# Block 2, layer 1: the division of the attention weights moved from VectorE to ScalarE

### What does this kernel compute?

```python
s_loc = jnp.where(m, s_loc, NEG_INF)                       # windowed_gqa; neighbourhood adds a bias
p = jax.nn.softmax(jnp.concatenate([s_loc, s_ctx, s_sink], axis=-1), axis=-1)
...
return (jnp.einsum('bkgqj,bjkd->bqkgd', p_loc, v_blk)
        + jnp.einsum('bkgqc,bckd->bqkgd', p_ctx, v_ctx))
```

### What was edited?

In layer 1 VectorE only inverts the sum and signals it on a new semaphore. ScalarE multiplies the weights of unit i-1 by the inverse (`divided`), as an activation with a scale from a tile, behind the exponential of unit i; the last unit's is placed ahead of the last two copies of turned weights. Layer 0's attention keeps the division on VectorE. One unused semaphore in the first block's HGRN part gives way to the shared step semaphore.

```diff
--- before.py
+++ after.py
@@ -1823,6 +1823,12 @@
                     kk = us[j]["keys"]
                     f(probsT(layer, j)[:, 0:kk], bank(turned + j % 2)[:, 0:kk], ACT.Copy).then_inc(sem("probsT_ready"), 1)
 
+                def divided(j):
+
+                    act.wait_ge(sem("probs_sum_inverted"), j + 1)
+                    pr = probs(layer, j)[:, 0:us[j]["keys"]]
+                    f(pr, pr, ACT.Copy, scale=stat[:, 12 + j % 4:13 + j % 4]).then_inc(sem("probs_ready"), 1)
+
                 for i in range(n + 2):
                     if i < n:
                         u = us[i]
@@ -1841,6 +1847,8 @@
                             w = 513 if u["kind"] == "window" else 512
                             f(pr[:, 0:w], scores_sb(i)[:, 0:w], ACT.Exp, bias=nm, accum_out=acc) \
                                 .then_inc(sem("probs_scaled_exp"), 1)
+                            if i:
+                                divided(i - 1)
                         else:
                             nth(act, "scores_ready")
                             act.wait_ge(sem("max_ready"), nth(act, "max_ready"))
@@ -1850,6 +1858,8 @@
                                 turned_copy(i - 2)
                         exps[0] += 1
                     else:
+                        if layer == 1 and i == n:
+                            divided(n - 1)
                         turned_copy(i - 2)
                 act.wait_ge(sem("o_ready"), nth(act, "o_ready", 2))
 
@@ -2124,10 +2134,7 @@
                         g = proj[:, HOG * S + j * 512:HOG * S + (j + 1) * 512]
                         ins = V.tensor_tensor(y3[:, 2 * j:2 * j + 2, 0:S], t.rearrange("p (a n) -> p a n", a=2),
                                               g.rearrange("p (a n) -> p a n", a=2), ALU.mult)
-                        if j == 0:
-                            step(ins)
-                        else:
-                            signal(ins, "o_a_ready")
+                        step(ins)
                     announce("hgrn_done")
 
                 return forget_abs, forget, decay_sums, level, merged, hgrn_normed
@@ -2696,8 +2703,12 @@
                         dve.wait_ge(sem("probs_scaled_exp"), nth(dve, "probs_scaled_exp"))
                         pr = probs(layer, j)[:, 0:us[j]["keys"]]
                         rs = stat[:, 12 + j % 4:13 + j % 4]
-                        step(V.reciprocal(rs, stat[:, 8 + j % 4:9 + j % 4]))
-                        signal(V.tensor_scalar(pr, pr, rs, None, ALU.mult), "probs_ready")
+                        total = stat[:, 8 + j % 4:9 + j % 4]
+                        if layer == 1:
+                            signal(V.reciprocal(rs, total), "probs_sum_inverted")
+                        else:
+                            step(V.reciprocal(rs, total))
+                            signal(V.tensor_scalar(pr, pr, rs, None, ALU.mult), "probs_ready")
                     if layer == 0 and i == 3:
                         hyena_gate(1)
                         hyena_y(1)
```

### What did one profiled run look like?

One profiled execution on the slowest core, in us unless ns is written; L12 is line 12 of the kernel. 1 busy time (PEld: TensorE's weight loads), 2 busy tenths in 40 slices (PEclk: granted clock), 3 DMA queues, 4 the chain that ended last, 5 costly groups with the idle time before them and its releaser, 6 DMA issues. The chain is left out here.

```text
span 2466.2 us, 34542 instructions
## 1 busy us (share of the span) xinstructions
PE 2340.2 (95%) x13639; PEld 2015.2 (82%) x13639; DVE 1808.7 (73%) x1730; ACT 1386.3 (56%) x1381; POOL 40.6 (2%) x42
## 2 busy tenths in 40 slices
PE   7998999999798899999999999999989999799988
PEld 7898899998798788888888888888866875668977
DVE  6664556557755589888988898889876757856684
ACT  6463544546364477777777777777753322534363
POOL 0100000000100000000000000000001000000100
PEclk9999999999999899999999999999999999999999
DMA  6234467664233299989999999999970220025300
GB/s 253 89 137 151 172 241 249 244 234 143 86 137 137 104 364 365 367 341 368 366 367 341 369 361 370 342 366 359 374 293 35 86 103 1 1 73 120 99 1 18
DMA packets 81797, 531.80 MB, mean 216 GB/s; under 512 B 16935, under 2 KB 17224, under 8 KB 17480
## 3 DMA queue, kind: packets, MB, share of 16 engines
q1 hardware_dynamic: 80704, 525.22, 57.7%
q10 hardware_dynamic: 968, 4.78, 0.6%
HBM read 528.91 MB, written 1.05 MB: 215 GB/s over the span
## 5 line engine op out<-in xcount | busy, mean ns | idle before, releaser
L2327 DVE TENSOR_TENSOR ring_low<-ring,M_high 128x2048 fp32r<-128x2048 f32 x336 | 760.8, 2290 | 105.2 <-ACT M_high L1319 97.9
L1319 ACT ACTIVATE M_high<-ring 128x2048 fp32r<-128x2048 f32 x336 | 632.3, 1910 | 2.6 <-DMA ring<-panels 1.9
L464 PE MATMUL ps<-M_high,xe_parts 128*128 128x512 f32 x1344 | 449.0, 397 | 2.0 <-DVE ring_low L2327 2.0
L464 PEld LDWEIGHTS ps<-M_high,xe_parts 128*128 128x128 f32 x1344 | 252.4, 188 | 54.0 <-issue 2.4
L464 PE MATMUL ps<-ring_low,xe_parts 128*128 128x512 f32 x672 | 261.9, 390 | 0.0
L2197 DVE TENSOR_TENSOR W_low<-ring,W_high 128x2048 fp32r<-128x2048 f32 x66 | 150.0, 2291 | 101.7 <-ACT W_high L1319 101.7
L464 PE MATMUL ps<-h_parts,ring_low 128*128 128x256 f32 x704 | 204.4, 290 | 0.0
L464 PE MATMUL ps<-h_parts,B_high 128*128 128x256 f32 x1024 | 193.8, 291 | 5.6 <-DVE h_parts L1959 5.1
L464 PE MATMUL ps<-M_high,hid_high 128*128 128x512 f32 x448 | 175.9, 393 | 2.2 <-DVE hid_low L2333 2.2
L1319 ACT ACTIVATE arena<-ps 128x256 f32<-128x256 f32 (+3 forms) x210 | 101.9, 485 | 131.4 <-PE ps L464 119.3
L1319 ACT ACTIVATE W_high<-ring 128x2048 fp32r<-128x2048 f32 x66 | 124.6, 1908 | 89.2 <-PE ps L464 89.2
(11 more groups left out here) (300 smaller groups left out, 4887.6 us busy)
## 6 DMA issues: line engine op xcount, KB each, us to landing
ring<-panels SPq DMA_DIRECT2D x496, 1024.0 KB, 4.8
arena<-rpb SPq DMA_DIRECT2D x32, 64.0 KB, 8.2
cst<-consts SPq DMA_DIRECT2D x1, 1632.0 KB, 12.2
xT<-x SPq DMA_DIRECT2D x1, 1024.0 KB, 4.9
cT<-ctx ACTq DMA_DIRECT2D x1, 1024.0 KB, 8.2
arena<-dft ACTq DMA_DIRECT2D x1, 1024.0 KB, 11.5
y<-xT ACTq DMA_DIRECT2D x1, 1024.0 KB, 3.9
proj<-w ACTq DMA_DIRECT2D x1, 512.0 KB, 8.3
```

The costliest lines, as they stand in the source:

```text
L464: return nc.tensor.matmul(o, w, m, start=start, stop=stop, skip_group_check=skip)
L1319: return nc.scalar.activation(o, i, fn, **kw)
L2327: V.tensor_tensor(wide_low(q, 0, PW), ring[:, (q % RING) * PW:(q % RING + 1) * PW], moe_high(q, 0, PW).bitcast(F32), ALU.subtract).then_in ...
```

### How fast was the old version?

| what | before |
|---|---|
| time, median of 3 (lowest to highest) | 2466.38 us (2466.13 to 2469.29) |
| time of the profiled execution; its span | 2468.29 us; 2466.2 us |
| TensorE busy, whole span | 2340.2 us (95%) |
| VectorE busy, whole span | 1808.7 us (73%) |
| ScalarE busy, whole span | 1386.3 us (56%) |
| the attention of layer 1, 2349 to 2432 us (83.0 us): TensorE, VectorE, ScalarE busy | 77.8, 72.2, 55.0 us |
| in it: the division on VectorE (L2700), 128x512, 32 times | 0.487 us each |

### Did it help?

New time over old: 1.0034, so close to no change.

| what | before | after |
|---|---|---|
| time, median of 6 (lowest to highest), same chip | 2466.43 us (2463.73 to 2469.29) | 2476.09 us (2471.74 to 2477.26) |
| profiled execution; its span | 2468.29; 2466.2 us | 2477.26; 2475.2 us |
| first to last maximum of layer 1, 31 periods | 77.6 us | 85.1 us |
| last maximum to the output projection's first matmul | 6.1 us | 6.8 us |

The change makes the kernel slower: ratio 1.0034, 95% interval 1.0022 to 1.0047, or 5 to 12 us.

A forecast was written before the change was run, and what follows sets the result against it. VectorE was taken to bound the kernel at 2.50 us a unit; a loop through ScalarE makes it 2.93, adding 13.3 us over 31 periods, plus 0.3 us drain: 2466.4 plus 13.6 is 2480 us, range 2474 to 2487.

The forecast's parts named there:

- the loop maximum, exponential, sum, division, context copy, next maximum: Layer 1 attention, through VectorE and ScalarE: the next maximum needs the context copy queued behind the division; 2.93 us a unit.
- 0.91 + 0.72 + 0.19 + 0.63 + 0.38 + 0.1 = 2.93 us: Maximum to exponential's start, exponential, its sum, division, context copy, starts and signals: 2.93 us a unit instead of 2.50.
- the prediction's 0.63 us: Division on ScalarE: a 128x512 activation from SBUF to SBUF was claimed to take about 0.63 us.
- the copy of the turned weights fit beside the maximum: On ScalarE, this 0.60 us copy, waiting for transposes that start with the division's end, was claimed to fit there.
- 13.3 were forecast: Between first and last maximum: 0.43 us more in each of 31 periods, 13.3 us.
- the drain: After the last maximum: two divisions on ScalarE, an estimated 0.3 us more.
- The way to no loss: ScalarE limited by its own work alone, 2.52 us a unit, near 2467 us; within 0.2% had chance 0.05.

### Why the prediction held, and where its sum was off

The main cause: the change puts a 0.71 us activation on ScalarE between the exponential of one unit and the context copy of the next, and the next maximum waits for that copy. A unit then takes 2.70 us in the neighbourhood half, where VectorE's work had set 2.41. An activation of that size added at that place to the kernel before, with VectorE still dividing, already takes the kernel from 2467.6 to 2473.0 us, although nothing waits for it. The same division placed ahead of the exponential, where ScalarE waits for the maximum, with the sum inverted earlier, makes the kernel 2457.6 us instead of the change's 2476.1.

*The direction and the loop.* The prediction named the loop maximum, exponential, sum, division, context copy, next maximum. With the transposes freed from the division, so that no loop through TensorE could contain it, that loop remained at 2.71 us a unit, and the kernel took 2473.3 us. Relief of VectorE was not worth nothing by itself: with no division on either engine the kernel takes 2456.4 us, and TensorE paces it at 2.19 us a unit. The change hides this gain under the longer loop.

*The size.* The step that was off is the sum "0.91 + 0.72 + 0.19 + 0.63 + 0.38 + 0.1 = 2.93 us": it added durations where the loop goes by starts. After the change the exponential's start to its sum's start is 0.63 us and not 0.72, and from there to the division 0.10 and not 0.19, since each instruction behind these starts about 0.09 us before the record of the one ahead of it ends. The division itself was mis-sized the other way: 0.706 us and not 0.63, of which the overlap leaves 0.61 between starts. With the context copy's 0.46 us to the next maximum the loop is 2.70 us. The earlier trace already held this: exponential at 2403.56 with 0.72 us, its sum at 2404.19.

The Trainium skill, in "ScalarE: Activation LUTs", section "What ACT_TABLE_LOAD costs", says that back-to-back activations overlap by about 93 ns; the trace agrees, with 0.09 us in this loop. The same section gives 186 ns + 0.833 ns an element with immediate operands, and some 93 ns more for each operand that points to a tile, which makes an estimate of 706 ns for 512 elements with a scale from a tile; the 32 divisions measured 706 ns. The first part alone makes an estimate of 613 ns; the prediction's 0.63 us came from squares of that shape, whose rows name no second tile, and they measured 634 ns.

*The second loop.* The prediction let the copy of the turned weights fit beside the maximum, and it does, with next to no room. It overlooked the scores, which TensorE computes behind transposes that now wait for ScalarE: in the 16 windowed units, with their extra copy of the sink, this path is the longer one, 2.78 us in most rounds and more in two. With the transposes freed those rounds all take 2.71. In the neighbourhood half it came within about 0.04 us of binding too, so an estimate from that margin is that 2.67 us a unit would remain if only the loop through the context copy were cut; no run did that. Moving the division ahead of the exponential shortened both loops.

*The account.* The loop was 0.23 us a unit too long in the sum, 7 us over 31 periods; the windowed half gives back about 1 us. The periods grew by 7.5 us where 13.3 were forecast, the drain by 0.7 us where 0.3 were. A further 0.8 us of the profiled difference lies ahead of this attention and was not traced to an edit: the first maximum starts at 2349.1 us before and at 2346.7 to 2350.0 us in the four profiled kernels with the change's other edit, in the first block, so one profile of each cannot settle it, and the executions of the kernel before spread over 5.6 us. 2476.1 us lies within the 2474 to 2487 that were forecast; that it came no further below the forecast 2480 owes something to luck, since some 2.5 us that the sum left out (windowed half, drain, and the part ahead) stood against the 7 us that it had too much.

*The way to no loss.* The prediction's counter-case was that ScalarE might be limited by its own work alone, near 2467 us. The run with the division ahead of the exponential (2457.6 us) shows that ScalarE's own work was never the limit: in starts it takes 2.1 us and fits into the 2.20 us of TensorE's pace. So the loss is the order in the queue and not the amount of work.

### What carries over to other kernels?

Work moved to an engine with idle time costs by where it stands in that engine's order: put it into a wait that the engine already has, not between two steps of the loop that feeds the other engines. In this case the same division made the kernel 10 us slower in the second place and 10 us faster in the first. Size a loop from start to start of the instructions in the trace, not by adding recorded durations, and look for every loop that passes through the moved work, the one through a third engine too. Halves of a change need not add: here one half alone gained 9.3 us of periods, the other alone cost 5.7, and together they cost 7.5.

### What did the runs show of the hardware?

An activation of 128x512 from SBUF to SBUF with a scale from a tile takes 706 to 716 ns in these runs (means of 32), against 582 to 597 ns for a copy of that size from PSUM; a value taken from another activation of the same shape, a square without a scale from a tile (634 ns), was 0.07 us short. The context copy's end to VectorE's maximum took 0.10 us wherever that wait bound, and 0.03 to 0.04 us passed from VectorE's own instruction ahead of it where that bound. TensorE's own pace for a unit, 2.19 to 2.20 us at a granted clock of 1.00 (both kernels that reached it, from 2359 us on), was hidden in the kernel before under VectorE's 2.41 to 2.60 us, although the profile counts TensorE as busy for 77.8 of 83.0 us there.
